# Reordering RWKV's chunk chain and the norms before the output projection in a hybrid decoder step

## The diff under test

On TensorE the order of RWKV's chunk work and of the norms is another one, and VectorE and ScalarE follow it. `chunk_inputs` loses its first third to a function of its own, `chunk_values`, which for the sample tile runs while TensorE waits for chunk 2's U. Chunk 2's reads of the state no longer stand behind the sample tile's `chunk_inputs`, which follows chunk 2's outputs. `rt_outputs` is cut in two: its first half goes ahead of chunk 2's reads, its second behind the chunks, where the two parts of `sample_reads` are moved too (one within chunk 3, one behind it). `rt_sample_state` goes ahead of `sample_outputs`. RWKV's means, variances and roots come before retention's, and in the projection RWKV's blocks are added before retention's. On VectorE DeltaNet's scaling (`dn_normed`) is moved from before chunk 2 to behind chunk 3. The banks that the projection holds open are passed over in the rotation.

```diff
 RW_K, RT_KS = (3, 4, 5), (6, 7)
-LANES_FIRST = (0, 1, 2, 7)
+LANES_FIRST = (0, 1, 2, 3)
 ORDER = ((0, 1, 2), (2, 0, 1))
...
         next_bank = [0]
+        kept_banks = set()
+
+        def bank_in_turn():
+
+            while next_bank[0] % 8 in kept_banks:
+                next_bank[0] += 1
+            return next_bank[0] % 8
...
-            b = next_bank[0] % 8
+            b = bank_in_turn()
             turn = len([1 for v in fills.values() if v[0] == b])
...
-            b = next_bank[0] % 8
+            b = bank_in_turn()
             turn = len([1 for v in fills.values() if v[0] == b])
...
+            def chunk_values(l, t):
+
+                wait(pe, natb_ok, l, t)
+                for k in range(2):
+                    for odd in range(2):
+                        freed(pe, l, 1, "products", t, k, odd)
+                b, full = fill(pe, l, "XV", t)
+                for x, h, odd, p in heads():
+                    for r in halves(t):
+                        i = mm(pe, b[r, h * HD:(h + 1) * HD], products(1, t, 1, x, 1)[r, :], nat[t][r, 2, h, :])
+                i.then_inc(full, 1)
+
             def chunk_inputs(l, y, t):
...
                 freed(pe, l, y, "XT", t, LEVELS[t] - 1)
-                if y:
-                    wait(pe, natb_ok, l, t)
-                    for k in range(2):
-                        for odd in range(2):
-                            freed(pe, l, 1, "products", t, k, odd)
-                    b, full = fill(pe, l, "XV", t)
-                    for x, h, odd, p in heads():
-                        for r in halves(t):
-                            i = mm(pe, b[r, h * HD:(h + 1) * HD], products(1, t, 1, x, 1)[r, :], nat[t][r, 2, h, :])
-                    i.then_inc(full, 1)
-                else:
+                if not y:
                     for name in ("dnk", "dnv"):
...
-            def rt_outputs(l):
+            def rt_outputs(l, some):
                 wait(pe, rtR_ok, l, 7)
...
                 rs = keys.rearrange("p a b c -> p (a b c)")
-                for p in range(2):
+                for p in some:
                     b, full = fill(pe, l, "rto", p)
...
                     else:
-                        i = mm(pe, bank[0:n, 0:c1 - c0], OT[:, k, t0:t0 + n], w[:, k, :], start=k == 0, stop=k == RW_K[-1])
+                        i = mm(pe, bank[0:n, 0:c1 - c0], OT[:, k, t0:t0 + n], w[:, k, :], start=k == 0, stop=k == RT_KS[-1])
                 return i
...
                 ahead = {}
-                first, rest = [0, 1, 2], [*RT_KS, *RW_K]
+                first, rest = [0, 1, 2], [*RW_K, *RT_KS]
...
                     ahead[t, c] = fill(pe, l, "out", t, c)
+                    kept_banks.add(fills[l, "out", t, c][0])
                     out_products(l, t, c, ahead[t, c][0], ks)
...
                 go_ahead(0, 0, first)
+                variances(l, 1, RW_K)
                 go_ahead(1, 0, first)
-                variances(l, 2, RW_K)
+                wait(pe, rtO_ok, l, 1)
+                means(l, RT_KS)
                 go_ahead(2, 0, first)
-                wait(pe, rtn_ok, l, 0)
-                for t in range(3):
-                    out_products(l, t, 0, ahead[t, 0][0], RT_KS)
-                go_ahead(0, 1, first + list(RT_KS))
+                variances(l, 2, RT_KS)
+                go_ahead(0, 1, first)
                 sample_state(l, 1, 0)
...
                 for t in range(3):
-                    out_products(l, t, 0, ahead[t, 0][0], RW_K).then_inc(ahead[t, 0][1], 1)
-                out_products(l, 0, 1, ahead[0, 1][0], RW_K).then_inc(ahead[0, 1][1], 1)
+                    out_products(l, t, 0, ahead[t, 0][0], RW_K)
+                out_products(l, 0, 1, ahead[0, 1][0], RW_K)
+                wait(pe, rtn_ok, l, 0)
+                for t in range(3):
+                    out_products(l, t, 0, ahead[t, 0][0], RT_KS).then_inc(ahead[t, 0][1], 1)
+                out_products(l, 0, 1, ahead[0, 1][0], RT_KS).then_inc(ahead[0, 1][1], 1)
+                kept_banks.clear()
...
                 rt_weights(l, (0, 1))
+                chunk_values(l, 0)
                 chunk_inputs(l, 1, 0)
...
                 rt_weights(l, (2, 3))
+                chunk_values(l, 1)
                 chunk_inputs(l, 1, 1)
...
                 chunk_outputs(l, 1, 1, states_and_cross)
+                rt_outputs(l, (0,))
+                chunk_reads(l, 1, 2)
+                chunk_outputs(l, 1, 2, lambda: chunk_values(l, 2))
                 chunk_inputs(l, 1, 2)
-                chunk_reads(l, 1, 2)
-                chunk_outputs(l, 1, 2, lambda: rt_outputs(l))
-                sample_reads(l, 1, 0)
                 chunk_reads(l, 1, 3)
-                chunk_outputs(l, 1, 3, lambda: sample_reads(l, 1, 1))
+                chunk_outputs(l, 1, 3, lambda: sample_reads(l, 1, 0))
+                sample_reads(l, 1, 1)
+                rt_outputs(l, (1,))
                 sample_turned(l, 1)
-                wait(pe, rtO_ok, l, 1)
-                means(l, RT_KS)
+                rt_sample_state(l)
                 sample_outputs(l, 1)
-                rt_sample_state(l)
-                variances(l, 1, RT_KS)
                 outputs_of_group(pe, l, 1)
...
-            def rt_summed(l):
-                for p in range(2):
+            def rt_summed(l, some):
+                for p in some:
                     b, free = take(dve, l, "rto", p)
...
             def rt_normed(l):
-                scaled(l, RT_KS, [par(l, "rt_ln", f) for f in range(2)], 3)
+                scaled(l, RT_KS, [par(l, "rt_ln", f) for f in range(2)], 6)
                 tt(OT[:, 6:8, :], OT[:, 6:8, :], rtz[:, 4:6, :], MUL).then_inc(rtn_ok.sem, 1)
...
             def rw_normed(l):
-                scaled(l, RW_K, [par(l, "ln_g", f) for f in range(3)], 5)
+                scaled(l, RW_K, [par(l, "ln_g", f) for f in range(3)], 3)
                 for f in range(3):
...
                 chunk_outputs(l, 1, 1)
+                chunk_reads(l, 1, 2)
                 copy_av(l, 2)
-                dn_normed(l)
-                chunk_reads(l, 1, 2)
                 chunk_outputs(l, 1, 2)
-                rt_summed(l)
+                rt_summed(l, (0,))
                 chunk_reads(l, 1, 3)
                 chunk_outputs(l, 1, 3)
+                dn_normed(l)
                 sample_turned(l, 1)
-                deviations(l, RT_KS)
+                rt_summed(l, (1,))
+                rt_state(l)
                 sample_outputs(l, 1)
                 rw_deviations(l)
-                rt_state(l)
+                deviations(l, RT_KS)
+                rw_normed(l)
                 rt_normed(l)
-                rw_normed(l)
                 residual(l)
...
                 prompt_chunk(l, 1, 1)
+                prompt_chunk(l, 1, 2)
                 chunk_inputs(l, 1, 2)
-                prompt_chunk(l, 1, 2)
                 sample_reads(l, 1, 0)
+                prompt_chunk(l, 1, 3)
                 sample_reads(l, 1, 1)
-                prompt_chunk(l, 1, 3)
+                head_roots(l, RW_K, GROUP_EPS)
                 head_roots(l, RT_KS, GROUP_EPS)
-                head_roots(l, RW_K, GROUP_EPS)
                 norm(l, 1)
```

## The computation

```python
def step(s, xs):                       # RWKV-7, sequential in the reference
    sa = jnp.einsum('bhvk,bhk->bhv', s, a_t)
    s = s * w_t[:, :, None, :] + sa[..., None] * b_t[:, :, None, :] + v_t[..., None] * k_t[:, :, None, :]
    return s, jnp.einsum('bhvk,bhk->bhv', s, r_t)

for l in range(DEPTH):
    z = _rmsnorm(x, W['ln_mix'][l]) @ W['w_in'][l]
    zdn, zrw, zrt = _split(z, (DN_P, RW_P, RT_P))
    o_dn = _delta_group(zdn, ...)       # 6 heads x 64, chunked, chunk 64; RMSNorm per head, gate
    o_rw = _rwkv_group(zrw, ...)        # 6 heads x 64; _head_groupnorm * ln_g + ln_b, bonus, gate
    o_rt = _retention_group(zrt, ...)   # 4 heads, dk 32, dv 64; _head_groupnorm * ln_g * silu(gate)
    x = x + jnp.concatenate([o_dn, o_rw, o_rt], axis=-1) @ W['w_out'][l]
    h = _rmsnorm(x, W['ln_ffn'][l])
    x = x + (_swiglu(h, ...) if l % 2 == 0 else _moe(h, ...))   # dense, or top 2 of 8 experts
```

## Where the time went without the edit

| | before |
|---|---|
| time, median of 3 | 1852.54 us |
| profiled execution: time / span | 1848.95 us / 1847.1 us |
| TensorE (PE) busy, of the span | 1803.9 us, 98% |
| VectorE (DVE) busy | 469.1 us, 25% |
| ScalarE (ACT) busy | 249.6 us, 14% |
| mean granted TensorE clock | 0.981 |
| chain that ended last | PE 93%, DVE 5%, ACT 1%, issue 1% |

### Its profile

One profiled execution on the slowest core, in us unless ns is written; L12 is line 12 of the kernel. 1 busy time (PEld: TensorE's weight loads), 2 busy tenths in 40 slices (PEclk: granted clock), 3 DMA queues, 4 the chain that ended last, 5 costly groups with the idle time before them and its releaser, 6 DMA issues.

```text
span 1847.1 us, 38826 instructions
## 1 busy us (share of the span) xinstructions
PE 1803.9 (98%) x17888; PEld 984.9 (53%) x17888; DVE 469.1 (25%) x1039; ACT 249.6 (14%) x574; POOL 91.6 (5%) x118
## 2 busy tenths in 40 slices
PE   8999899999999999989999999999999999999997
PEld 6778885766665777878563333333333333333332
DVE  2436656100001343664640011011000100100031
ACT  2342222100001144221200000000000000000001
POOL 0000014000000000011300000000000000000000
PEclk9999989999999999997989999999999999999999
DMA  7330022633320432001499999999999999999992
GB/s 247 103 106 3 3 67 89 282 137 137 137 103 17 135 118 73 3 3 68 150 356 387 411 406 415 402 418 414 411 414 404 414 406 422 417 405 419 414 414 92
DMA packets 66665, 453.64 MB, mean 246 GB/s; under 512 B 10208, under 2 KB 37152, under 8 KB 42048
## 3 DMA queue, kind: packets, MB, share of 16 engines
q1 hardware_dynamic: 60704, 431.43, 58.2%
q0 software_dynamic: 5376, 19.49, 2.8%
q10 hardware_dynamic: 416, 0.16, 0.0%
HBM read 441.47 MB, written 9.60 MB: 244 GB/s over the span
## 4 chain that ended last, share of the span: by engine, by line
PE 93%; DVE 5%; ACT 1%; issue 1%; DMA 0%; DVEq 0%; SPq 0%; ACTq 0%
PE bank L544 91%; DVE ring L1426 1%; PE bank L558 1%; DVE work L1426 1%; DVE hT L1426 1%; DMA X<-x_in_dram 0%; DVE X L1426 0%; DVE work L1429 0%; DVE hT L1832 0%; DVE AV L1764 0%; ACT ring L2282 0%; ACT work L2397 0%; ACT L2286 0%; DVE work L2173 0%; ACT work L2546 0%
## 5 line engine op out<-in xcount | busy, mean ns | idle before, releaser
L544 PE MATMUL bank<-ring,hT 128*32 128x512 f32 (+2 forms) x6336 | 625.3, 537 | 0.0
L544 PEld LDWEIGHTS bank<-ring,hT 128*32 128x32 f32 (+1 forms) x6336 | 223.0, 112 | 400.5 <-issue 388.6
L544 PE MATMUL bank<-hT,ring 128*128 128x288 f32 x1632 | 404.2, 407 | 1.5 <-DVEq L1479 1.5
L544 PE MATMUL bank<-ring,work 128*32 128x512 f32 (+4 forms) x3168 | 390.8, 569 | 0.0
L544 PEld LDWEIGHTS bank<-hT,ring 128*128 128x128 f32 x1632 | 308.4, 190 | 98.0 <-issue 13.8
L1426 DVE TENSOR_TENSOR work<-work,bank 128x384 f32<-128x384 f32 (+2 forms) x142 | 77.8, 560 | 763.7 <-ACT work L2519 502.1
L544 PEld LDWEIGHTS bank<-ring,work 128*32 128x32 f32 (+3 forms) x3168 | 129.5, 116 | 238.4 <-issue 235.3
L2519 ACT ACTIVATE work<-bank 128x512 f32<-128x512 f32 (+1 forms) x48 | 26.1, 544 | 549.3 <-PE bank L544 549.3
L544 PE MATMUL bank<-ring 64*64 64x64 f32 (+10 forms) x1152 | 73.2, 276 | 3.1 <-DVE SS L1426 2.7
L2282 ACT ACTIVATE ring<-bank 128x32 f32<-128x32 f32 (+8 forms) x148 | 41.8, 331 | 183.3 <-PE bank L544 158.7
L2124 DVE COPY hT<-bank 128x512 f32<-128x512 f32 x8 | 5.5, 692 | 226.4 <-PE bank L544 226.4
(11 more groups left out here) (257 smaller groups left out, 1064.2 us busy)
## 6 DMA issues: line engine op xcount, KB each, us to landing
ring<-moe_dram SPq DMA_DIRECT2D x168, 2048.0 KB, 11.2
ring<-ffn_dram SPq DMA_DIRECT2D x22, 1536.0 KB, 12.8
ring<-w_in_dram SPq DMA_DIRECT2D x18, 1536.0 KB, 6.3
ring<-w_out_dram SPq DMA_DIRECT2D x2, 1536.0 KB, 6.9
work<-w_out_dram SPq DMA_DIRECT2D x2, 1280.0 KB, 8.7
ring<-w_out_dram SPq DMA_DIRECT2D x2, 1280.0 KB, 10.0
ring<-w_in_dram SPq DMA_DIRECT2D x2, 1152.0 KB, 5.0
C<-consts_dram SPq DMA_DIRECT2D x1, 1912.5 KB, 16.0
```

Source lines behind the costliest of these rows:

```text
L544: return nc.tensor.matmul(out, lhsT, rhs, start=start, stop=stop, skip_group_check=True)
```

## Measured

About level: a run takes 0.24% more time than it did.

The changed kernel took 1857.41 us (median of 7 runs, 1853.64 to 1860.47) beside 1854.03 us (1850.48 to 1854.54) for the kernel before: a ratio of 1.0024, 95% interval 1.0013 to 1.0035. It is slower by 3.4 us; 1846.5 us was forecast. A second series gave 1.0024 again (1.0007 to 1.0041).

A forecast was written before the change was run, and what follows sets the result against it. The prediction took TensorE to bound the kernel in the mixer's tail, mostly through its clock. From 1852.5 us it took 2 us for waits and 4 us for the clock, giving 1846.5 us, between 1835 and 1857.

The forecast's parts named there:

- The waits: Around the norms in the mixer's tail: less waiting of TensorE, 1 us a layer saved, 2 us in both.
- the place ahead of RWKV's means: Between sample outputs and RWKV's means: TensorE has nothing to do there, counted against the saving, without a size of its own.
- no wait stands ahead of RWKV's or retention's blocks of the projection: In the projection: no wait expected for RWKV's blocks or retention's behind them; the gap before retention's was 0.78 us.
- The clock: At retention's outputs: the fall comes some 2 us of full-speed work later, saving 2 us a layer, 4 in both.
- The case against: In the norms: retention's means move behind RWKV's, more work runs at 1.2 GHz, 2 to 2.5 us more a layer: 1857 us.

The follow-up runs named there:

- delayed kernel before: The kernel before with five 128x128 matmuls put in front of each layer's input projection: 1853.60 us, ratio 1.0017 to the kernel before.
- the norm part of the change alone: The kernel before with only the new order of norms, roots, projection and retention state, chunks in the old order: 1855.06 us beside 1850.86 us, ratio 1.0024.

## Afterwards

### Why the prediction was wrong

The forecast was 1846.5 us, 6 us faster: 4 us from a later fall of the clock and 2 us from fewer waits. The kernel became 3.4 us slower (1857.41 against 1854.03 us, ratio 1.0024, interval 1.0013 to 1.0035).

**The main cause.** TensorE is busy for 98% of the span, so what it waits more is added to the time. It was idle for 43.2 us in both traces of the kernel before and for 46.1 and 46.0 us in the two of the changed kernel, 2.9 us more, and no saving of the clock stood against it. Each execution's span times (1 - mean granted clock) estimates what it lost to the half clock. Without that loss the changed kernel takes 1814.2 us (mean of 17 executions) and the kernel before 1810.6 (63), 3.6 us more (95% interval 2.4 to 4.8), of which the idle time makes 2.9. The loss itself is 40.4 us against 38.1, where 4 us less was forecast.

**The waits: the step that failed, with the wrong sign.** The forecast had less waiting, 2 us in both layers; TensorE idled 2.9 us more, 2.6 of them in the stretches that the change reorders. The sum counted the 0.78 us ahead of retention's blocks, which did go, and left out three waits on VectorE that came: 0.86 us a layer ahead of the sample tile's `AV` (0.17 us before), 0.62 us ahead of RWKV's means, where retention's variances no longer stand to fill the time, and 0.74 us ahead of retention's variances, whose squares now stand behind RWKV's on VectorE. That the order of work on VectorE is the reason of the last is read from the order and not tested. The forecast had named the place ahead of RWKV's means as one where TensorE has nothing to do, but gave it no price. That no wait stands ahead of RWKV's or retention's blocks of the projection was right.

**The clock: the second step that failed.** The forecast let the clock fall 2 us of work later and rise at the same point as before: 2 us saved a layer. The fall came about 6 us later in the work and the rise about 3 us later. The chunks (from RWKV's first `AV` matmul to the transposes of the sample tile's U) took 27.1 to 27.8 us instead of 30.5 to 30.9, and the norms with the projection behind them 47.9 us instead of 44.9, mostly because the sample outputs with the retention state (3.37 us) and RWKV's means (3.22 us against 1.62) now ran at half clock. The net is 17.1 us at half clock a layer instead of 20.5, worth about 1.7 us by estimate. That this is close to 2 is luck: both points were off. And the saving did not reach the whole kernel, since the clock was at half for 75.6 and 86.5 us in all in the two traces of the changed kernel and for 72.3 and 72.1 us in those of the kernel before.

**The case against.** A later rise with the fall where it was, 2 to 2.5 us a layer, was the forecast's strongest case against itself, and gave 1857 us. The measured 1857.41 us meets that number, but not its mechanism: the fall moved too, the rise cost 3.0 us in the norms, and the chunks gave 3.2 us back on average. The sum took the later fall and the later rise as alternatives, and they happen together.

**Retention's outputs in two pieces.** In the kernel before, this cut alone made it take 1868.3 us against 1850.7, nearly all through the clock: the loss to the half clock was 56.7 us against 37.6, and chunks and norms took 80.1 to 80.4 us a layer against 75.5 to 75.8. In the kernel before, the clock can even come back right behind the uncut piece: in one execution with five short matmuls ahead of each layer it rose again after 7 us, and chunks and norms took 69.1 and 70.0 us. That execution was the shortest of its twelve (1843.68 us, median 1853.60), and had a granted clock of 0.985; ones with a clock like that are few. Of 63 undelayed executions of the kernel before, nine had a clock of 0.982 or more, all below 1847 us; without them its median is 1851.0 us instead of 1850.9. In the changed kernel the cut is not what costs: with the outputs in one piece again it took 1857.2 us, with the same loss and the same rest.

**One trace was taken for the kernel.** The sum started from one execution, as if the low clock came at a fixed place. In 22 traced layers the instructions from DeltaNet's last transposes to retention's, which no edit changed, took 58.7 to 59.0 us where their first fall of the clock came 15.9 to 16.8 us after their start, 60.7 to 61.2 us where it came at 14.3 to 14.7 or at 17.3 to 17.5 us, 62.0 to 62.3 us where it came at 5.0 to 5.5 us, and 64.2 us at 4.6 us. In the first pair of traces 3.4 us of the 4.7 us between the spans are this stretch of layer 0, with identical instructions. The Trainium skill ("TensorE: Matmul & The Clock Gate", Part 1) says that the window over which the chip judges activity is free-running and "doesn't reset when your kernel starts". The spread of one kernel's executions fits, 1840.16 to 1857.97 us for the kernel before in one series, though no run shows that this is its reason.

**What stays open.** The idle time explains 2.9 of the 3.6 us beside the clock; the rest is not shown. The slower start in the traces of the changed kernel (1.6 us, below) may have part in it, and whether the change has anything to do with that start is not known. Whether the changed kernel loses more to the clock than the kernel before is not settled either: 2.2 us, interval 0.0 to 4.5, and 1.9 us, -1.0 to 4.7, within one series.

### What to carry to other kernels

Where TensorE is busy nearly all the time and its clock falls, keep two accounts: idle time, and time at half clock. Span times (1 - granted clock) gives the second for each timed execution, without a trace; here it showed that a loss that looked like the clock's was mostly waiting. An order is judged by where the clock falls and where it rises, and by the waits that it opens: each filler that is moved leaves a gap to be priced. In one kernel here, cutting a 4 us piece of wide matmuls in two cost 17.5 us, in another nothing, so such a cut has to be tried. A trace is of one execution: say where its time lies among the others before resting on it. Where one stretch of identical instructions differs by 5 us between traces, move the whole program a little and trace again before believing a difference of 4 us.

### What the runs showed of the hardware

- Being busy did not keep TensorE at full clock. Before the fall at 264.8 us in the kernel before, it was busy for 2.00 of 2.00 us (262 to 264 us) and then idle for 0.17 us, and from 266 to 284 us it was at half clock and busy without a gap on record; with retention's outputs cut it stayed at half clock for 31 us. The Trainium skill ("TensorE: Matmul & The Clock Gate", Part 1) ties the low clock to an idle or cold engine; these rows do not agree, and the measurement decides here.
- What stood ahead of the rises at the end of these stretches were matmuls with 128 rows and 128 to 320 columns: retention's outputs in the delayed kernel before (24 of the matmuls in their row have 128 rows), retention's means before, RWKV's means and the first blocks of the projection after. The same piece did not do so each time: with the norm part of the change alone, layer 0, the outputs in one piece (270.84 to 274.99 us) brought no rise, and in its layer 1 the clock rose during the chunks and fell again within 4 us.
- The beginning alone can cost 1.6 us: the first 617 instructions of layer 0's projection took 136.7 us in both traces of the undelayed changed kernel and 135.1 us in those of the kernel before. Between 14 and 17 us the changed kernel's trace has 3 or 4 of these matmuls in a microsecond, that of the kernel before 5 or 6, and the windows print a granted clock of 1.00 in both. That 1.00 is no measurement: the clock's record begins at 17.0 and 16.8 us in the slower two and at 12.2 and 12.6 us in the faster two, and the view prints 1.00 where there is none. By the rates, the slower two were at half clock until about 17 us (an estimate).
